# A two-layer hybrid decoder trunk: gate, transfer and scan orders changed, and parts begun ahead of their entry

### What does this kernel compute?

```python
def reference(...):
    ...
    for l in range(DEPTH):  # DEPTH = 2
        xp, new_p = trunk_layer(xp, pos_p, lp, zero_states, None)      # 512 prompt tokens
        ...
        xs, new_s = trunk_layer(xs, pos_s, lp, st, past)               # 8 x 4 sample tokens

def trunk_layer(x, pos, lp, states, past):
    ...
    h = rmsnorm(x, lp['norm1'])
    (a_q, a_k, a_v, a_iq, a_ik, a_iw, r_q, r_k, r_v, r_g,
     c_q, c_f, c_i, c_g, m_z, m_xbc, m_dt, gates) = jnp.split(h @ lp['w_in'], SPLIT_POINTS, axis=-1)
    ...                                          # A: sparse attention -> o_a
    o_b, ret_new = retention_mixer(r_q, r_k, r_v, r_g, pos, states[0])
    o_c, hgrn_new = hgrn2_mixer(c_q, c_f, c_i, c_g, lp['lb'], lp['hgrn_norm'], states[1])
    o_d, ssm_new, conv_new = mamba2_mixer(m_z, m_xbc, m_dt, lp['A_log'], lp['dt_bias'], lp['D_skip'],
                                          lp['conv_w'], lp['conv_b'], lp['ssm_norm'], states[2], states[3])
    branches = jnp.stack([o_a, o_b, o_c, o_d], axis=2).astype(dtype)
    up = jnp.einsum('btnw,nwd->btnd', branches, lp['w_branch'])
    g = jax.nn.sigmoid(gates.reshape(B, T, N_BRANCH, D_MODEL).astype(F32))
    merged = jnp.sum(g * up.astype(F32), axis=2).astype(dtype)
    x = x + merged @ lp['w_out']
    ff_gate, ff_up = jnp.split(rmsnorm(x, lp['norm2']) @ lp['w_gu'], 2, axis=-1)
    x = x + (jax.nn.silu(ff_gate) * ff_up) @ lp['w_down']

def hgrn2_mixer(...):
    forget = lb + (1.0 - lb) * jax.nn.sigmoid(f)
    logf = jnp.log(jnp.maximum(forget, MIN_FORGET))
    ...                                          # chunked scan over exp of sums of logf

def ssd_chunk(h, x, dt, a, Bm, Cm):
    cum = jnp.cumsum(a, axis=1)
    ...
    CB = jnp.einsum('bnhs,bmhs->bnmh', Cm, Bm)
    intra = jnp.einsum('bnmh,bmhp->bnhp', CB * seg * dt[:, None, :, :], x)
    cross = jnp.einsum('bnhs,bhps->bnhp', Cm, h) * jnp.exp(cum)[..., None]
    w = jnp.exp(cum[:, -1:] - cum) * dt
    h_new = jnp.exp(cum[:, -1])[:, :, None, None] * h + jnp.einsum('bmhp,bmhs->bhps', x * w[..., None], Bm)
    return h_new, intra + cross
```

### What does the change do?

- Gates: a gate's last copy releases its PSUM bank before the sigmoid; GpSimd waits for the sigmoid by a semaphore of its own (`gate_ready`).
- HGRN2: VectorE computes the forget gates of the first tile inside the retention part; ScalarE takes their logs and GpSimd scales the first keys and gains before they enter the part.
- Convolution: the step sizes come first, the two halves of the input are waited for apart, the residual comes back after them; the share of products ahead of it is smaller.
- Scan: the prompt state is updated behind the sum of squares, the next tile's segments are formed behind y; for the sample tile the decay sums come ahead of the turned states, and the spread of B behind the sum of squares. TensorE waits for all new states before the last two branch products.
- Feed-forward: TensorE and VectorE no longer wait for all engines to leave the scan; the first products wait for the merged first half alone.
- Weights are issued one job later in retention; semaphores of a group are cleared inside a later part by the sync engine.

The core of the diff ("..." marks lines left out):

```diff
                     act.wait_ge(S("x_saved"), 16)
                 ins = act.activation(dst[:, at // P, t], bank[:, 0:HALF], ACT.Copy)
                 if at == 3 * P and half == 1:
-                    ach.link(act, ins)
-                    ins = act.activation(dst, dst, ACT.Sigmoid)
                     ins.then_inc(S("taken_act"), 1)
+                    act.wait_ge(S("taken_act"), taken_by(k)[1])
+                    act.activation(dst, dst, ACT.Sigmoid).then_inc(S("gate_ready"), 1)
...
             u = merged_by(k) - 1
             t = slice(half * HALF, half * HALF + HALF)
             pool.wait_ge(S("taken_act"), taken_by(k)[1])
+            pool.wait_ge(S("gate_ready"), gates_by(k))
...
                 def _(dve):
+                    def first_forget(dve):
+
+                        fi, f2 = arena[:, 2560:3072], stage[:, 1536:2048]
+                        for w in range(4):
+                            dve.wait_ge(S(f"spilled{w}"), spilled_by("xbc1", w))
+                        dve.wait_ge(S("next_tile_in"), 16)
+                        L(dve, dve.tensor_tensor(fi, fi, oml, ALU.mult))
+                        L(dve, dve.tensor_tensor(fi, fi, lb, ALU.add))
+                        L(dve, dve.tensor_scalar(f2, fi, 1e-30, 2.0 ** -60, ALU.max, ALU.min))
+                        dve.tensor_scalar(fi, fi, 2.0 ** -60, None, ALU.max).then_inc(S("first_forget"), 1)
...
                         if last:
+                            first_forget(dve)
                             for half in range(2):
...
+                            clear(sp, "a")
                         if i >= 2:
-                            stream(sp, min(job0 + i - 1, job0 + 2), l)
...
-            with Part("hgrn", "c", 5) as hgrn:
+            with Part("hgrn", "c", 5, ("pe", "act", "pool")) as hgrn:
                 @hgrn.gpsimd
                 def _(pool):
...
                         pool.tensor_tensor(g4, g4, bc(ghg, 1, 4), ALU.mult).then_inc(S("c_gain"), 1)
+                        if i == 0:
+                            hgrn.enter("pool", pool)
+                            pool.memset(A, 0.0).then_inc(S("c_A_zero"), 1)
...
-                        act.wait_ge(S("c_forget"), i + 1)
+                        if i == 0:
+                            act.wait_ge(S("first_forget"), 1)
+                        else:
+                            act.wait_ge(S("c_forget"), i)
...
                     forget_logs(0)
+                    hgrn.enter("act", act)
                     share.point("act", act)
...
-                    for w in range(4):
-                        dve.wait_ge(S(f"spilled{w}"), spilled_by("xbc1", w))
                     L(dve, dve.memset(ps[4][:, :], 0.0))
-                    forget(0)
                     share.point("dve", dve)
...
+                            clear(sp, "b")
...
-            share_c = Share("wb20", [4] + [1] * 8)
...
+                    act.preload_act_table_set(LN_EXP)
+                    act.wait_ge(S("dt_abs"), 1)
+                    act.activation(ea, alog, ACT.Exp)
+                    ach.link(act, act.activation(au, au, ACT.Exp, scale=-1.0))
+                    act.activation(au, au, ACT.Ln, bias=ones[:, 0:1]).then_inc(S("dt_log"), 1)
...
+                    sp.dma_start(xT[:, 0:4, :], saved_x[:, 0:4, :]).then_inc(S("x_left_back"), 16)
...
+                    clear(sp, "c")
...
                     pool.wait_ge(S("ssm_decays"), 1)
-                    pool.wait_ge(S("hs_turned"), 8)
                     for half in range(2):
+                        pool.wait_ge(S("hs_turned"), 4 * half + 4)
...
                                 mm = pe.matmul(ps[0][r, 2 * P:2 * P + 2], ident[0:NS, 0:NS], wt[0:NS, 2 * q:2 * q + 2])
+                            pe.wait_ge(S("a_spread"), 1)
+                            for qq in range(4):
+                                mm = pe.matmul(ps[0][:, 384 + qq * NB:384 + qq * NB + NB], y[0:NS, qq * P:qq * P + P], K("seqhot")[0:NS])
                             mm.then_inc(S("d_rows"), 1)
...
-                            pe.wait_ge(S("a_spread"), 1)
-                            for qq in range(4):
-                                mm = pe.matmul(ps[1][:, qq * NB:qq * NB + NB], y[0:NS, qq * P:qq * P + P], K("seqhot")[0:NS])
-                            mm.then_inc(S("ssm_decay_sums"), 1)
...
                     pe.wait_ge(S("d_y_taken"), 5)
+                    pe.wait_ge(S("ssm_new"), 8)
                     finish_to("pe", pe, "wb31")
...
                             act.activation(qt, ps[0][:, 0:258], ACT.Copy).then_inc(S("d_rows_taken"), 1)
+                            act.activation(dec.rearrange("p q b -> p (q b)"), ps[0][:, 384:416], ACT.Exp).then_inc(S("ssm_decays"), 1)
...
-                            act.wait_ge(S("ssm_decay_sums"), 1)
-                            act.activation(dec.rearrange("p q b -> p (q b)"), ps[1][:, 0:32], ACT.Exp).then_inc(S("ssm_decays"), 1)
...
-                        dve.wait_ge(S("d_out"), i + 1)
                         if last:
                             msk = K("qmask").rearrange("p (b t) -> p b t", b=NB)
+                            dve.wait_ge(S("d_out"), 5)
...
-                            dve.wait_ge(S("ssm_decays"), 1)
-                            dve.wait_ge(S("hs_used"), 8)
-                            dve.tensor_tensor(Bx, bc(qt[:, P:2 * P], 1, NB), bc(K("hsel"), 2, P), ALU.mult).then_inc(S("b_spread"), 1)
                         else:
-                            if i == 0:
-                                L(dve, dve.tensor_copy(hp[:, :], ps[4][:, :]))
-                            else:
-                                L(dve, dve.tensor_tensor(v3(hp, P, 8), v3(hp, P, 8), bc(ec[:, 2, :], 2, 64), ALU.mult))
-                                L(dve, dve.tensor_tensor(hp[:, :], hp[:, :], ps[4][:, :], ALU.add))
+                            dve.wait_ge(S("d_out"), i + 1)
...
+                        if last:
+                            dve.wait_ge(S("hs_used"), 8)
...
                         dve.tensor_reduce(ss[0:m, :], v3(t, m, 2), AX, ALU.add).then_inc(S("d_sq"), 1)
-                        if not last:
-                            segments(i + 1)
+                        if last:
+                            dve.tensor_tensor(Bx, bc(qt[:, P:2 * P], 1, NB), bc(K("hsel"), 2, P), ALU.mult).then_inc(S("b_spread"), 1)
+                        elif i == 0:
+                            L(dve, dve.tensor_copy(hp[:, :], ps[4][:, :]))
+                        else:
+                            L(dve, dve.tensor_tensor(v3(hp, P, 8), v3(hp, P, 8), bc(ec[:, 2, :], 2, 64), ALU.mult))
+                            L(dve, dve.tensor_tensor(hp[:, :], hp[:, :], ps[4][:, :], ALU.add))
                         share.point("dve", dve)
                         share.point("dve", dve)
                         dve.wait_ge(S("d_rstd"), i + 1)
                         L(dve, dve.tensor_tensor(v3(y, m, 2), v3(y, m, 2), bc(ss[0:m, :], 2, 256), ALU.mult))
                         dve.tensor_tensor(y[0:m, :], y[0:m, :], gssm[0:m, :], ALU.mult).then_inc(S("d_y"), 1)
+                        if not last:
+                            segments(i + 1)
...
-                b = min(range(2 if early else 0, 8), key=lambda i: free[i])
+                b = min((3, 4, 5, 2, 6, 7) if early else range(8), key=lambda i: free[i])
...
-            with Part("ff", "f", 8) as ff_part:
+            with Part("ff", "f", 8, ("pe", "dve")) as ff_part:
                 @ff_part.sync
                 def _(sp):
+                    clear(sp, "d")
                     stream(sp, len(jobs), l)
 
                 @ff_part.tensor
                 def _(pe):
-                    ff_part.enter("pe", pe)
-
+                    pe.wait_ge(S("merged"), merged_by(END["wb30"] - 1))
                     for n, p in order:
+                        if (n, p) == (0, 2):
+                            pe.wait_ge(S("merged"), merged_by(END["wb31"] - 1))
+                        if (n, p) == (1, 2):
+                            pe.wait_ge(S("taken_act"), taken_by(len(table) - 1)[1])
...
+                    dve.wait_ge(S("ssm_stored"), 32)
                     left_sums(0)
+                    dve.wait_ge(S("merged"), merged_by(END["wb31"] - 1))
+                    dve.wait_ge(S("proj_ready"), END["wb31"])
                     for step in range(4):
                         right_sums(0, step)
```

More of the change, by code:

```diff
@@ L128 @@
 LN_EXP = "natural_log_exp_and_others"
-LAYER_SEMS = ("proj_ready", "taken_act", "gated", "weights_in0", "weights_in1", "dve_step", "act_step",
+LAYER_SEMS = ("proj_ready", "taken_act", "gated", "gate_ready", "first_forget", "weights_in0", "weights_in1", "dve_step", "act_step",
               "merged", "spilled0", "spilled1", "spilled2", "spilled3", "h_ready", "next_tile_in", "ret_stored", "hgrn_stored", "ssm_stored", "x_saved", "x_back", "x_left_back", "q_in",
@@ L149, in S @@
             if group[0] is not None:
```

(36 more changed lines are left out.)

### What did one profiled run look like?

One profiled execution on the slowest core, in us unless ns is written; L12 is line 12 of the kernel. 1 busy time (PEld: TensorE's weight loads), 2 busy tenths in 40 slices (PEclk: granted clock), 3 DMA queues, 4 the chain that ended last, 5 costly groups with the idle time before them and its releaser, 6 DMA issues. The chain is left out here.

```text
span 3542.1 us, 45039 instructions
## 1 busy us (share of the span) xinstructions
PE 3277.5 (93%) x17822; PEld 2297.7 (65%) x17822; DVE 1760.9 (50%) x3079; ACT 778.3 (22%) x1700; POOL 677.3 (19%) x680
## 2 busy tenths in 40 slices
PE   4999899998998889999979988999999888999998
PEld 2644555577676768888846435455766676788886
DVE  2056488134535447665412573960345434566753
ACT  1123323122323221000001223231233232110000
POOL 0010221201221143342000003112012212333400
PEclk9999999999999999999989999999999999999999
DMA  4222255533223133222232214547231330322221
GB/s 131 75 99 76 72 193 193 195 108 130 87 72 116 40 99 96 72 89 73 65 103 78 85 67 142 179 138 268 75 123 64 102 97 14 128 89 72 89 69 70
DMA packets 272577, 366.05 MB, mean 103 GB/s; under 512 B 36862, under 2 KB 168830, under 8 KB 272228
## 3 DMA queue, kind: packets, MB, share of 16 engines
q1 hardware_dynamic: 231196, 260.81, 22.5%
q0 software_dynamic: 21504, 75.51, 6.4%
q10 hardware_dynamic: 19656, 26.75, 2.1%
HBM read 312.72 MB, written 50.31 MB: 102 GB/s over the span
## 5 line engine op out<-in xcount | busy, mean ns | idle before, releaser
L439 PE MATMUL ps<-hT,ring 128*128 128x272 f32 x3072 | 778.1, 405 | 39.2 <-ACT xT L487 19.4
L439 PEld LDWEIGHTS ps<-hT,ring 128*128 128x128 f32 x3072 | 579.0, 195 | 196.2 <-issue 48.7
L433 PE MATMUL ps<-ring,hT 128*128 128x512 f32 (+2 forms) x1440 | 613.2, 569 | 41.2 <-DVE hT L691 21.1
L433 PEld LDWEIGHTS ps<-ring,hT 128*128 128x128 f32 (+1 forms) x1440 | 248.2, 190 | 305.4 <-issue 272.9
L439 PE MATMUL ps<-branchT,ring 128*128 128x272 f32 x1024 | 261.9, 411 | 23.9 <-ACT arena L490 12.1
L2608 PE MATMUL ps<-hT,ring 128*128 128x272 f32 x1136 | 275.7, 392 | 0.0
L439 PEld LDWEIGHTS ps<-branchT,ring 128*128 128x128 f32 x1024 | 199.0, 199 | 80.9 <-ACT arena L490 13.8
L2608 PEld LDWEIGHTS ps<-hT,ring 128*128 128x128 f32 x1136 | 215.8, 190 | 44.5
L2608 PE MATMUL ps<-arena,ring 128*128 128x272 f32 x720 | 172.7, 393 | 7.0 <-SPq L214 7.0
L2608 PEld LDWEIGHTS ps<-arena,ring 128*128 128x128 f32 x720 | 136.6, 190 | 35.8 <-issue 7.8
L1020 DVE MAX8 branchT<-arena 32x8 f32<-32x2080 f32 x64 | 148.2, 2316 | 2.2
(11 more groups left out here) (489 smaller groups left out, 4728.7 us busy)
## 6 DMA issues: line engine op xcount, KB each, us to landing
ring<-in_w_in SPq DMA_DIRECT2D x44, 2048.0 KB, 7.8
ring<-in_w_gu SPq DMA_DIRECT2D x44, 1024.0 KB, 6.7
spill<-stage ACTq DMA_DIRECT2D x72, 256.0 KB
arena<-spill SPq DMA_DIRECT2D x16, 1024.0 KB, 5.7
ring<-in_w_branch SPq DMA_DIRECT2D x16, 1024.0 KB, 5.0
ring<-in_w_down SPq DMA_DIRECT2D x8, 1536.0 KB, 6.5
ring<-in_w_down SPq DMA_DIRECT2D x8, 1280.0 KB, 5.7
ring<-in_w_out SPq DMA_DIRECT2D x4, 2048.0 KB, 10.3
```

The costliest lines, as they stand in the source:

```text
L433: mm = pe.matmul(bank[0:m, 0:w], hT[:, c, t0:t0 + m], slot3(j)[:, c, 0:w], start=(c == 0), stop=(c == kn - 1))
L439: mm = pe.matmul(bank[:, 0:HALF], slot3(j)[:, c, at:at + P], src, start=(c == 0), stop=(c == kn - 1))
```

### How long did it take before?

| | before |
|---|---|
| time, median of 3 (lowest to highest) | 3549.74 us (3544.9 to 3549.85) |
| the profiled execution: time, span | 3543.99 us, 3542.1 us |
| TensorE matmul busy | 3277.5 us, 93% |
| VectorE busy | 1760.9 us, 50% |
| ScalarE busy | 778.3 us, 22% |
| GpSimd busy | 677.3 us, 19% |
| granted TensorE clock, mean | 0.971 |
| HBM traffic over the span | 102 GB/s |

### Did it help?

The edit saved 2.2% of the run time.

The changed kernel takes 3470.02 us (median; 3468.92 to 3475.27) against 3549.32 us (the kernel before, now over four executions): 79.3 us less, a ratio of 0.9782 with a 95% interval of 0.9769 to 0.9794. The profiled execution's span is 3468.0 us. Lines of the profile after have new numbers: L439 is now L444, L1671 is L1697, L2320 is L2351, L2457 is L2488, L2608 is L2645.

The account below looks back on a forecast made before the run. TensorE, busy 93% of the span, was taken to set the time; 4 + 7.5 + 3 + 3.5 - 2 = 16 us a layer, 32 us in two, less a fifth, 26 us, gave 3523 us, range 3508 to 3540 us.

Parts of the forecast that it names:

- four kinds of wait: TensorE's first-layer waits: 11.7 us ahead of y's transposes, 6.0 us gate banks, 4.3 us HGRN2's first logs, 3.5 us feed-forward entry.
- The strongest case for slower: Retention: weight loads a tile later arrive late, some 10 us a layer, other waits return: 3560 us; chance of slower 0.05.
- The scan's term: Scan: y comes earlier and the sample tile's wait falls; 7.5 of the 11.7 us a layer go.
- the gates' term: Gates: bank released ahead of the sigmoid, next product's bank still waits on ScalarE; half of 6.0 us, 3 us a layer.
- The fifth taken off for returning waits: Whole sum: a fifth off 32 us for waits that come back at the next bank or engine, leaving 26 us.
- the first forget gates: HGRN2: first forget gates and logs move into the end of retention; about 4 of 4.3 us a layer go.
- the wait at the feed-forward entry: Feed-forward: products and weight sums needing only the merged first half start early; 3.5 us a layer gained.
- the new wait for SSM states: Scan: TensorE newly waits for the last new SSM states; about 2 us a layer lost.

### Why was the prediction wrong?

The kernel became 79.3 us faster, from 3549.32 to 3470.02 us, where 26 us were forecast, with 3508 us as the lower end of the range. The direction and the bound held: TensorE sets the time. The main cause of the gain is that TensorE waits less from retention to the feed-forward part: its idle time there was halved, from 54.4 to 27.5 us in the first layer. Beside it, TensorE's matmuls ran faster, because fewer of them fell into stretches at half clock (1.2 GHz in place of 2.4). Over the whole kernel the profiled executions are 74.1 us apart, 54.2 us in TensorE's idle time and 19.9 us in its busy time, with the same matmuls.

The table gives what the forecast had for each part of the change in both layers, what the kernel loses when that part alone is put back (median time), and how the loss divides in the profiled execution, read from its span and TensorE's busy time (us):

| part | forecast | lost | lost, profiled | of it idle | of it busy |
|---|---|---|---|---|---|
| scan's orders | 15 | 30.4 | 36.3 | 23.1 | 13.2 |
| convolution's order | nothing | 22.5 | 23.9 | 16.2 | 7.7 |
| gates' order | 6 | 15.0 | 15.4 | 5.8 | 9.6 |
| weight loads in retention | nothing | 13.4 | 12.1 | 8.4 | 3.7 |
| first forget gates | 8 | 12.7 | 7.9 | 7.1 | 0.8 |
| the whole change | 26 | 79.3 | 74.1 | 54.2 | 19.9 |

A median loss is known to some 7 us; the right-hand columns are of one execution each. The sum failed in four steps.

- **The list of waits was cut short: two parts of the change stood at nothing.** The prediction named four kinds of wait that the change touches. The same view of waits also held 9.7 us for banks that wait for gate copies, 8.0 us of it in the convolution, and 4.2 us for retention's rotated tiles (lines below). With the convolution's order put back alone the kernel loses 22.5 us; with the weight loads of retention issued a job earlier again it loses 13.4 us. Together these are 35.9 us, the largest share of the miss.

```profile
PE ps L439 <- ACT xT L487: 9.7, 2, 8.0
...
PE ps L1388 <- DVE arena L1499: 4.2, 1, 4.2
```

- **The strongest case for slower had the wrong sign.** It held that weight loads issued a tile later would arrive late. They did not; the earlier order made the sync engine stand at a ring slot with the next tile's read behind it. Before, tile 3's read went out at 794.49 us, behind the weight load, and TensorE waited 4.18 us for it; after, it goes out about 5 us ahead of the weight load and the wait is 0.88 us.
- **Waits were priced at their length.** The prediction summed idle time alone, and 19.9 of the 74.1 us gained are busy time: the granted clock of the scan's stage went from 0.94 to 1.00, retention's from 0.97 to 1.00. That the slow stretches follow the waits is shown by a run that takes no wait away: with TensorE kept busy on useless matmuls in three waits a layer, the half-clock stretches behind them vanished, and the kernel before became 5.5 us faster (0.9982, interval 0.9973 to 0.9992). It gave back only a third of half the length of the stretches, so such a stretch cannot be priced from its length either: the next wait grew from 0.27 to 1.51 us in one place, and a new stretch appeared in another.
- **The scan's term was too small, and the gates' term lacked the clock.** For the scan 15 us were forecast in two layers, and its orders are worth 30.4 us. The wait that was named, ahead of y, fell by less than forecast, 5.8 us a layer and not 7.5; the rest is slow clock (13.2 us) and waits that were not named: of the 23.1 us of idle time that come back with the old orders, the wait ahead of y is 12.4 us. For the gates half of the wait was to come back at the next bank, and it did: the old order costs 5.8 us of idle time in two layers against 6 us forecast. The 9.6 us of slower matmuls beside it were not in the sum. The fifth taken off for returning waits had no row behind it.

What held: the first forget gates, 4 us a layer forecast, cost 12.7 us when put back alone, 7.1 us of idle time by the profiled executions; the wait at the feed-forward entry went from 3.5 to 0.3 us in the traces (not tried alone); the new wait for SSM states is 1.3 us where 2 us were forecast. VectorE's chain in the sample tile did run faster once GpSimd's scaling had moved: the scale by the norm weights takes 0.68 us on 32 rows, and 1.42 us before. The Trainium skill says in "GPSIMD Engine Reference", section Specifications, that GpSimd shares its SBUF interfaces with VectorE, with contention where a VectorE instruction has two SBUF inputs. The trace agrees: the slow rows are such instructions beside GpSimd's, and a row with one input in PSUM took 0.68 us beside GpSimd.

The page "ScalarE: Activation LUTs" of the Trainium skill, section What ACT_TABLE_LOAD costs, gives about 1283 ns for a table load. The trace agrees with 1.28 us; before, a gate's last bank was held through one load and the 2.02 us sigmoid, and a second load stood ahead of the next copy.

The five parts put back one by one lose 94.0 us, more than the 79.3 us of the whole, even without the feed-forward entry. The parts seem not to be independent, but with some 7 us on each figure the excess is not clear of the noise. In the profiled executions most of the excess is busy time (35.0 us against 19.9), that is, slow clock. How the overlap divides was not tried.

### What carries over to other kernels?

Go through every line of the view of waits for the engine that sets the pace, and ask of each whether the change touches what ended it; a part of a change without a named wait is not worth nothing until its lines have been looked for. Where the granted clock of a stage is under 1.00, a wait may cost more than its length; how much more has to be tried, for here the parts gave back from 0.8 us (first forget gates) to 13.2 us (scan) of busy time beside the idle time. An engine's issue order is a wait of its own: a weight load that stood for a free slot held the tile's read behind it, and the read then took 11.2 us to land instead of 5.6.

### What did the runs show of the hardware that was not expected?

TensorE's granted clock did not fall only behind the long waits. In the kernel before with TensorE kept busy it fell to 1.2 GHz behind a run of narrow products (8 to 64 columns on 32 rows, with no wait named between them), and 14 records of a product took 5.16 us where they took 3.48 us at 2.4 GHz. The same run of narrow products left the clock up in the kernel before, so the run alone does not bring the fall. The wait ahead of it, some 6 us before the slow stretch, was 0.76 us there and 0.34 us in the kernel before; whether that makes the difference was not tried.
